# Moving the modulation products of layer 1, and a final norm in the token layout

**Profiler page.** How to read it: one execution, slowest core, us unless ns; L and a number is a source line. 1 busy time by engine, 2 the same in 40 slices (tenths; PEclk the granted TensorE clock), 3 DMA queues, 4 the chain that set the end, 5 groups by cost and what they waited for, 6 DMA issues and landing times.

```text
span 2978.6 us, 51068 instructions
## 1 busy us (share of the span) xinstructions
PE 2846.6 (96%) x15596; PEld 2561.4 (86%) x15596; DVE 2033.5 (68%) x3656; ACT 1197.0 (40%) x1579; POOL 650.1 (22%) x293
## 2 busy tenths in 40 slices
PE   6888999999999999999989899999999999999998
PEld 4558999989999888888879799999999988888886
DVE  3444698998898455555565639999989945555555
ACT  2344333335555333333342433333555533333333
POOL 0300345553343100000000005555434320000000
PEclk8799999999999999999999999999999999999999
DMA  8423878764777777777734245555477777777774
GB/s 271 167 78 97 227 223 234 225 200 142 204 208 211 226 225 224 224 226 224 226 118 127 78 137 166 171 168 159 146 208 204 209 220 227 223 227 225 225 225 128
DMA packets 477953, 569.92 MB, mean 191 GB/s; under 512 B 46584, under 2 KB 407316, under 8 KB 477844
## 3 DMA queue, kind: packets, MB, share of 16 engines
q1 hardware_dynamic: 477556, 568.43, 63.9%
q10 hardware_dynamic: 288, 0.13, 0.0%
HBM read 466.05 MB, written 102.37 MB: 191 GB/s over the span
## 4 chain that ended last, share of the span: by engine, by line
issue 66%; PE 19%; POOL 12%; SPq 1%; DVE 1%; POOLq 0%; ACT 0%; DMA 0%; DVEq 0%; ACTq 0%
PE PS L1200 17%; POOL ULO L689 11%; SPq L460 1%; POOL AR L676 0%; POOLq L686 0%; SPq L442 0%; PE PS L1024 0%; PE PS L1026 0%; PE PS L1025 0%; PE PS L994 0%; DMA RAW<-in_peer_v_dram 0%; PE PS L1263 0%; POOL AR L683 0%; POOL AR L681 0%; DMA RAW<-in_a_in_w_dram 0%
## 5 line engine op out<-in xcount | busy, mean ns | idle before, releaser
L689 POOL TENSOR_TENSOR ULO<-UT,UHI 128x1024 fp32r<-128x1024 f32 x256 | 626.2, 2446 | 1662.4 <-ACT UHI L854 1662.4
L1174 PE MATMUL PS<-HH,UHI 128*128 128x384 f32 x2048 | 699.9, 342 | 15.9 <-POOL ULO L689 15.9
L1176 PE MATMUL PS<-HH,ULO 128*128 128x384 f32 x2048 | 687.4, 336 | 0.0
L1175 PE MATMUL PS<-HL,UHI 128*128 128x384 f32 x2048 | 686.7, 335 | 0.0
L1537 DVE STREAM_TRANSPOSE UT<-URAW 128x1024 f32<-128x1024 f32 x256 | 568.6, 2222 | 149.4 <-ACT UHI L854 60.3
L854 ACT ACTIVATE UHI<-UT 128x1024 fp32r<-128x1024 f32 x256 | 271.1, 1060 | 710.2 <-PE PS L1176 669.2
L1358 DVE TENSOR_TENSOR WLO<-RAW,WHI 128x1024 fp32r<-128x1024 f32 x322 | 394.5, 1225 | 232.9 <-ACT WHI L737 232.0
L1200 PE MATMUL PS<-WHI,EHI 128*128 128x512 f32 x1536 | 473.2, 389 | 2.5 <-DVE WLO L1358 2.5
L1200 PE MATMUL PS<-WLO,EHI 128*128 128x512 f32 x1536 | 472.9, 389 | 0.0
L1200 PE MATMUL PS<-WHI,ELO 128*128 128x512 f32 x1536 | 472.8, 389 | 0.0
L1174 PEld LDWEIGHTS PS<-HH,UHI 128*128 128x128 f32 x2048 | 386.3, 189 | 30.2 <-issue 20.4
(11 more groups left out here) (179 smaller groups left out, 2706.4 us busy)
## 6 DMA issues: line engine op xcount, KB each, us to landing
URAW<-in_peer_u_dram SPq DMA_DIRECT2D x1024, 128.0 KB, 3.0
RAW<-in_peer_v_dram SPq DMA_DIRECT2D x256, 512.0 KB, 4.2
gelu_dram<-GEL SPq DMA_DIRECT2D x256, 192.0 KB, 2.0
AR<-gates_dram SPq DMA_DIRECT2D x128, 384.0 KB, 3.5
SIN_<-gelu_dram SPq DMA_DIRECT2D x256, 192.0 KB, 3.1
gates_dram<-AR SPq DMA_DIRECT2D x80, 512.0 KB, 3.6
MODR<-in_mod_w_dram SPq DMA_DIRECT2D x96, 256.0 KB, 3.4
RAW<-in_peer_wq_dram SPq DMA_DIRECT2D x32, 512.0 KB, 3.9
```

Source lines behind the costliest of these rows:

```text
L689: pool.tensor_tensor(ULO[k][:, :], UT[:, k, :], UHI[k][:, :].bitcast(F32), ALU.subtract).then_inc(s_ulo, 1)
L1174: nc.tensor.matmul(PS[:, k, 0:T], UHI[k][:, cols], HH[:, c_, :], start=c_ == 0, stop=False)
L1175: nc.tensor.matmul(PS[:, k, 0:T], UHI[k][:, cols], HL[:, c_, :], start=False, stop=False)
L1176: ins = nc.tensor.matmul(PS[:, k, 0:T], ULO[k][:, cols], HH[:, c_, :], start=False, stop=c_ == KC - 1)
```

**Timings so far.**

| what | value |
|---|---|
| median of three runs | 2986.87 us |
| the profiled execution, its span | 2980.34 us, 2978.6 us |
| busy share of TensorE, VectorE, ScalarE, GpSimd | 96%, 68%, 40%, 22% |
| granted TensorE clock over the execution | 0.981 |
| 320 to 673 us (layer 0's first score tiles): TensorE and VectorE busy of 353 us | 345.86, 318.97 us |
| 1760 to 2096 us (layer 1's): TensorE and VectorE busy of 336 us | 331.14, 309.08 us |
| a VectorE operation on 128x1024 (L1358), mean | 1225 ns |
| from the last VectorE copy's end (2974.46 us) to the end of the span | 4.1 us |
| DMA in most slices of the `V` stage: busy share, rate | 0.7 to 0.8, 223 to 227 GB/s |
| a 512 KB load of `V`, from issue to landing, median | 4.2 us |

**Reference program.**

```python
for l in range(DEPTH):                                    # DEPTH = 2
    mp = jnp.split(jax.nn.silu(c_ctx) @ mod_w[l] + mod_b[l], 6, axis=-1)
    ms = [m[:, None, :] for m in jnp.split(jax.nn.silu(c) @ mod_w[l] + mod_b[l], 6, axis=-1)]
    hp = modulate(rms_norm(xp, norm1_g[l]), mp[0], mp[1])  # x * (1 + scale) + shift
    ...                                                    # layer 0: attention and pooling; layer 1: gated convolution
    xp = xp + mp[2] * yp
    hp = modulate(rms_norm(xp, norm2_g[l]), mp[3], mp[4])
    xp = xp + mp[5] * peer(hp, peer_wq[l], peer_subkeys[l], peer_u[l], peer_v[l])
    ...                                                    # the same for xs with ms
y_prompt = rms_norm(xp, final_g)
y_sample = rms_norm(xs, final_g)
```

**Change tried.**

- Four more blocks of layer 1's products (24 to 27) go into attention, and attention's blocks are issued behind the transposes of the probabilities instead of behind the next scores. Blocks 28 to 31 go behind the mean of squares of norm 1, 32 to 37 behind that of norm 2, 38 to 43 ahead of `c_out`, 44 to 47 behind norm 3. None is left in the score stage.
- Blocks 32 to 38 are loaded in the third quarter of layer 0's `V` stage, half a block (512 KB) behind each pair of tiles; blocks 39 to 45 between the weights of `c_in`; 46 and 47 between those of `c_out`. The loads of blocks up to 30 are issued ahead of `a_out`'s units 2 to 7.
- VectorE turns the rows at new places: row 5 in attention, 6 behind it, 7 behind norm 1, 8 behind norm 2, 9 and 10 ahead of `c_out`, 11 behind norm 3.
- In layer 1's `V` stage `xT` is transposed into token layout (24 transposes, with 24 copies by ScalarE), and the gate and the final weight are spread over 128 partitions. After the last `V` tile VectorE multiplies PSUM by the gate and adds, ScalarE squares with a running sum and takes the root, VectorE refines and scales, and the tiles are stored.

```diff
-        LATE1 = ((16,), (17,), (18, 19), (), (20, 21), (22, 23))
+        LATE1 = ((16,), (17, 18, 19), (20, 21), (22, 23), (24, 25), (26, 27))
+        FRONTB = 32
+        GAP = {1: range(28, 32), 2: range(32, 38), "c_out": range(38, 44), 3: range(44, 48)}
...
                 mpe.mark(f"t{b}", ins)
+                for m in LATE1[b]:
+                    late_mod(m)
...
                     scores(b + 2)
-                for m in LATE1[b]:
-                    late_mod(m)
...
                 if l:
+                    for b in GAP[2]:
+                        late_mod(b)
                     project("c_in", 2 * KC)
+                    for b in GAP["c_out"]:
+                        late_mod(b)
                     pe.wait_ge(s_hlo, 3 * KC + 4)
                     project_out("c_out")
                 norm(2 * l + 1)
+                for b in GAP[2 * l + 1]:
+                    late_mod(b)
...
                         s_tile(t // 2, t % 2)
-                        b = products_beside(l, t)
-                        if b is not None:
-                            next_mod(b)
...
-                    v_loads(q * quarter, (q + 1) * quarter)
+                    if l == 0 and q == 2:
+                        sp.wait_ge(s_glast[QUARTERS - 1], 16)
+                        for i in range(q * quarter, (q + 1) * quarter):
+                            v_load(i, i % 2)
+                            n, kk = divmod(i - q * quarter, 2)
+                            if n < 7:
+                                load_mod(FRONTB + n, kk)
+                    else:
+                        v_loads(q * quarter, (q + 1) * quarter)
...
+                if l:
+                    pe.wait_ge(s_gel, P * LAYERS + 2)
+                    for k in range(KC):
+                        v_tile(k + 1, 0)
+                        v_tile(k + 1, 1)
+                        if k >= 2:
+                            pe.wait_ge(s_xbe, k - 1)
+                        for tile in range(TT):
+                            ins = nc.tensor.transpose(PS[:, k % 2, tile * P:tile * P + P], xT[:, k, tile * P:tile * P + P], IDENT[:, :])
+                        ins.then_inc(s_xb, 1)
...
+            for tile in range(TT):
+                act.wait_ge(s_xf, tile + 1)
+                nc.scalar.activation(FSQ, XF[:, tile, :], ACT.Square, scale=1.0 / 32, accum_out=FMS[:, tile:tile + 1]).then_inc(s_fms, 1)
+                act.wait_ge(s_fms, 2 * tile + 1)
+                nc.scalar.activation(FRT[:, tile:tile + 1], FMS[:, tile:tile + 1], ACT.Abs_reciprocal_sqrt, bias=EPST[:, :]).then_inc(s_fms, 1)
...
+            for tile in range(TT):
...
+                own.do(V.tensor_tensor(XF[:, tile, :].rearrange("p (a b) -> p a b", a=2), PS[:, 2 + 2 * tile:4 + 2 * tile, :],
+                                       GB[:, min(tile, 1), :].rearrange("p (a b) -> p a b", a=2), ALU.mult))
+                V.tensor_tensor(XF[:, tile, :], XF[:, tile, :], XS[:, tile, :], ALU.add).then_inc(s_xf, 1)
+            for tile in range(TT):
+                finish(tile)
```

More of the change, by code:

```diff
@@ L76 @@
 SLOTS = 4
[L79 to L94, removed]
 S_LEVEL1, S_LEVEL2 = 18, 6
@@ L190, in build_step @@
         TABLE = sb("TABLE", [P, 1])
+        EPST = sb("EPST", [P, 1])
+        GROW = sb("GROW", [P, 2, KC])
         MEAN1 = sb("MEAN1", [P, P])
@@ L216, in build_step @@
         XS = ar(0, TT, D)
-        HOMES = [MODR[:, 0, :, :], MODR[:, 1, :, :], UT[:, :, :], URAW[:, :, :, :].rearrange("p a b c -> p a (b c)")]
-        HOMES += [ar(3072 + 2048 * i, 2, D) for i in range(4)]
+        WIDE = [MODR[:, 0, :, :], MODR[:, 1, :, :], UT[:, :, :], URAW[:, :, :, :].rearrange("p a b c -> p a (b c)")]
+        WIDE += [ar(3072 + 2048 * i, 2, D) for i in range(4)]
+        HOMES = [[w[:, 0, :], w[:, 1, :]] for w in WIDE[:SLOTS]]
+        HOMES += [[ar(at, D), ar(at + D, D)] for at in (3072, 9216, 11264, 4352, 6400)]
         Z = ar(0, 10, T)
@@ L266, in build_step @@
         YA = ar(3844, 386)
-        YT = ar(3072, KC, T)
-        YTOK = ar(6144, TT, D)
+        GB = ar(8192, 2, D)
+        FG = ar(10240, D)
+        XF = ar(11264, TT, D)
+        FSQ = ar(14336, D)
+        FMS, FRT, FNT = (ar(15360 + 4 * i, 4) for i in range(3))
         PS = ctx.enter_context(nc.psum_tensor("PS", [P, 8, 512], F32))
         GD = nc.dram_tensor("gates_dram", [LAYERS, P // 2, P, HALVES, 2 * HALF], F32, kind="Internal").ap()
+        GR = nc.dram_tensor("gate_rows", [2, D], F32, kind="Internal").ap()
         SD = nc.dram_tensor("gelu_dram", [LAYERS, P, P, T], F32, kind="Internal").ap()
@@ L290, in build_step @@
         early_in = [sem(f"early_in{i}") for i in range(EARLY * PARTS)]
-        mod_in = [sem(f"mod_in{i}") for i in range(SLOTS)]
-        next_in = [sem(f"next_in{i}") for i in range(2)]
+        mod_in = [sem(f"mod_in{i}") for i in range(9)]
         s_mrow = sem("s_mrow")
@@ L332, in build_step @@
         s_vtile, s_yd = sem("s_vtile"), sem("s_yd")
+        s_eps = sem("s_eps")
         s_at = sem("s_at")
         s_cm = sem("s_cm")
-        s_yt, s_ytr, s_ye = sem("s_yt"), sem("s_ytr"), sem("s_ye")
+        s_grow, s_rows = sem("s_grow"), sem("s_rows")
+        s_xb, s_xbe = sem("s_xb"), sem("s_xbe")
+        s_xf, s_fms = sem("s_xf"), sem("s_fms")
         s_out = sem("s_out")
@@ L346, in build_step, with transfers, landed @@
         LATE0 = range(12, 16)
-        LATE1 = ((16,), (17,), (18, 19), (), (20, 21), (22, 23))
-        def bank_of(row):
[L352 to L356, removed]
+        LATE1 = ((16,), (17, 18, 19), (20, 21), (22, 23), (24, 25), (26, 27))
+        FRONTB = 32
+        GAP = {1: range(28, 32), 2: range(32, 38), "c_out": range(38, 44), 3: range(44, 48)}
+        HOME_OF = {b: b % SLOTS for b in range(EARLYB, FRONTB)}
+        HOME_OF.update(zip(range(FRONTB, 48), (4, 0, 1, 2, 3, 5, 6, 0, 1, 2, 3, 5, 7, 8, 0, 1)))
+        def transfers(b):
+            return 1 if b < FRONTB - 1 else 2
+        def landed(b):
+            return 16 * sum(transfers(a) for a in HOME_OF if a <= b and HOME_OF[a] == HOME_OF[b])
+        def bank_of(row):
+            return (5, 6, 7, 1, 7, 7, 7, 2, 5, 6, 7, 2)[row]
         pe_names = ["hm", "kv", "ktok", "rot", "s0", "s1"]
@@ L388, in s_tiles @@
                 step(i, 1)
-        NORM_BANK = (2, 0, 2, 0, 2)
+        NORM_BANK = (2, 0, 2, 0)
         def filled(stage, pair):
@@ L407, in _ @@
                     (R_N2, norm2_g.rearrange("l (p k) -> p l k", k=KC)),
-                    (R_FIN, final_g.rearrange("(a p k) -> p a k", a=1, k=KC)),
                     (R_CTX, c_ctx.rearrange("(a p k) -> p a k", a=1, k=KC)),
@@ L428, in mod_rows @@
                 return mod_w[l, :, seg * D:seg * D + D].rearrange("(p k) m -> p k m", k=KC)[:, 2 * part:2 * part + 2, :]
[L430 to L433, removed]
             sp.dma_start(XS[:, 0, :], x_prompt[0, :, :]).then_inc(s_x, 16)
@@ L441, in _ @@
             for b in range(EARLYB):
-                sp.dma_start(HOMES[b], mod_rows(b)).then_inc(early_in[b], 16)
+                sp.dma_start(WIDE[b], mod_rows(b)).then_inc(early_in[b], 16)
             def unit_free(n):
@@ L450, in load_late_mod, with load_mod @@
                     sp.wait_ge(s_mrow, b - 7 if b < 12 else b - 3)
-                    sp.dma_start(HOMES[b % SLOTS], mod_rows(b)).then_inc(mod_in[b % SLOTS], 16)
+                    sp.dma_start(WIDE[b % SLOTS], mod_rows(b)).then_inc(mod_in[b % SLOTS], 16)
+            def load_mod(b, kk):
+                sp.dma_start(HOMES[HOME_OF[b]][kk], mod_rows(b)[:, kk, :]).then_inc(mod_in[HOME_OF[b]], 16)
             def load_q(u):
@@ L499, in _ @@
                 load_a_out(u)
-            load_late_mod(LATE0[-1] + 1, FRONTB)
+            load_late_mod(LATE0[-1] + 1, FRONTB - 1)
             for u in range(2, KC):
                 load_a_out(u)
+                if u < 4:
+                    sp.wait_ge(s_mrow, FRONTB - 4)
+                    load_mod(FRONTB - 1, u - 2)
             def load_u(l, t, k):
@@ L536, in _ @@
                     wc = c_in_w[0, :, :]
-                    with sp.Fori(0, 4) as i:
+                    pieces = [(b, kk) for b in range(39, 46) for kk in range(2)]
+                    for i in range(4):
                         for q in range(6):
@@ L543, in _ @@
                                          .rearrange("(p k) m -> p k m", k=KC)).then_inc(raw_in[q % 2], 16)
[L544 to L547, removed]
+                            if q in ((3, 4, 5), (1, 2, 4, 5), (1, 2, 4, 5), (1, 2, 4))[i]:
+                                b, kk = pieces.pop(0)
+                                sp.wait_ge(s_mrow, 38)
+                                load_mod(b, kk)
+                    for u in range(KC):
+                        unit_free(UNIT0["c_out"] + u)
+                        sp.dma_start(RAW[:, u % 2, :], c_out_w[0, u * P:u * P + P, :]).then_inc(raw_in[u % 2], 16)
+                        if u in (3, 4, 5, 6):
+                            sp.wait_ge(s_mrow, 44)
```

(125 more changed lines are left out.)

**Forecast.** TensorE was taken to bound layer 0's first score tiles, busy 345.86 of 353 us. Score tiles -27, attention's blocks and clock -4, tail -10 and late weights +3 gave -38 us: 2949 us, range 2938 to 2964 us.

**Outcome.** Change in run time: -1.7%.

The kernel now takes 2935.18 us, the median of four runs (2933.71 to 2937.61), against 2986.07 us before: a ratio of 0.9834, with a 95% interval from 0.982 to 0.9847. That is 50.9 us less. The forecast was 38 us less, 2949 us with 2938 us as the lower bound: the direction was right and the gain was larger than the range allowed.

A forecast was written before the change was run, and what follows sets the result against it.

The forecast's parts named there:

- The forecast, 27 us: Layer 0's first score tiles: 347.4 us against layer 1's 319.7 us without the products, so about 27 us less.
- the tail: After the last `V` tiles: 28.6 us falls to some 15 us; 10 us gained after 3 us for transposes.
- the new transposes in layer 1's `V` stage: Twenty-four transposes in the V stage were to cost about 3 us, leaving 10 us of the tail's gain.
- the term for attention: Attention's eight earlier blocks leave the path and busier gaps keep the clock up: 4 us gained for both.
- The allowance of 3 us for late weights: Layer 0's V stage, third quarter: 512 KB more per pair of tiles; 3 us added for late weights.
- the 0.77 of the forecast: DMA busy share taken for layer 0's V stage, near 0.77 at about 225 GB/s, with 64 GB/s to be added.
- The opposite outcome: V stage and c_in: 14 MB not absorbed, 65 us waiting less 41 us gains, giving 3011 us; slower: 0.03.

**Why the forecast had the direction right and the gain too small.**

The kernel went from 2986.1 to 2935.2 us, 50.9 us less. The main cause is that 24 blocks of products left a stage in which TensorE was busy nearly all the time: layer 0's first 72 score tiles fell from 347.4 to 319.6 us, 27.8 us. With 22 of the 24 blocks' loads left out but all products in place that stage still took 347.3 us, so it was TensorE's time and not the loads. The forecast, 27 us, came from layer 1's tiles, which had no products beside them and took 319.7 us. That step held to within a microsecond, and VectorE gave none of it back.

The second largest part was the tail. The forecast let it fall from 28.6 to 15 us and counted 3 us for the new transposes in layer 1's `V` stage. It fell from 28.6 to 13.9 us, and the `V` stage grew by 6.2 us, from 524.4 to 530.6. The net is 8.5 us, where 10 were counted. This is read from the two traces; no run changed the tail alone. Of the growth, 1.3 us are longer waits for VectorE, 3.0 us in place of 1.7. Behind one of them, of 2.1 us, TensorE ran at half speed for over 3 us, with pairs of products of 1.05 us in place of 0.62, which cost about 1.7 us. That leaves about 3 us for the transposes, as counted. In a trace of another kernel with the same tail, in which the clock stayed at 1.00 there, the stage took 528.3 us.

The step that failed is the term for attention, which was far too small, and what it mis-sized is the granted clock. "The eight blocks that attention already had leave the path as well, and busier gaps should keep the clock up: I count a gain of 4 us for both." The 4 us were not worked out from rows. Attention became 11.0 us shorter (80.6 to 69.6 us) against the profiled execution of before, and 13.2 us against a longer one, while its clock went from 0.72 to 0.88. With attention's twelve blocks put back behind the next scores the kernel took 2945.8 us. With them still there, on the path, and useless products in the waits, it took 2935.46 us, as with the blocks in the waits (2935.18 us). And useless products alone, put into the kernel before, made it 9.8 us faster (2986.33 to 2976.49 us). So work in the waits makes the gain through the clock; that it was wanted work, taken off the path, shows no further gain in these runs. The score products of attention show why: 48 matmuls took 515 ns each after idle waits and 385 ns with the waits filled, and single batches of them 5.49 us at a clock of 0.50 and 2.86 us at 1.00.

The levels are the two that TensorE has, 1.2 and 2.4 GHz. The Trainium skill's page "TensorE: Matmul & The Clock Gate", section "What's actually happening", says of this that "the default state is throttled, and activity releases the throttle". The 5.49 and 2.86 us agree with it, and so does the gain from work whose result is thrown away. The profile of before had the price in sight. Attention stood at a clock of 0.72, and like batches of score products took 5.49 and 2.86 us in it:

```profile
126.28 5.49 PE L1098 MATMUL PS<-AR 64*128 64x384 f32 x12
152.72 2.86 PE L1098 MATMUL PS<-AR 64*128 64x384 f32 x12
```

An estimate from these numbers: a mean of 0.72 between 0.5 and 1 puts 56% of the stretch at half speed. If TensorE's 60 us of busy time are shared in the same way, full speed would save about 17 us of them, as much as all the waits there (16.5 us), where the forecast counted 4 us.

A second part of the shortfall lies in what the sum was set against. The profiled execution of before took 2980.3 us, and its median was 2986.1. Unchanged, the kernel ran between 2979.5 and 2993.6 us, and a trace of a longer execution had 2.8 us more ahead of attention and 2.2 us more in it, each at a lower clock, with the first 72 score tiles of each layer unchanged. So part of what a usual execution of before loses at half speed is not in the first trace: against that trace the stretches add up to 44.3 us, against the longer one (span 2985.7 us) to 51.4 us. That the spread is the clock's is shown for these stretches of one long execution; what decides it from one execution to the next was not settled. With useless products in attention's waits seven runs spread over 5.5 us, where twelve of the kernel before beside them spread over 12.7 us.

The allowance of 3 us for late weights was not needed. The half blocks beside layer 0's `V` tiles raised the rate there to 285 GB/s, at a DMA busy share of 0.84. TensorE was busy 115.0 of 115.0 us in that quarter. In `c_in` its longest wait for weights stayed at 2.0 us. The stretch from the first `V` product to `c_out` took 654.6 us, 2.4 us more than in the first trace of before and no more than in the longer execution. That stage of the kernel before had a share of 0.73 at 224 GB/s, less than the 0.77 of the forecast; in proportion to the bytes it would have come to 0.93, so the share grew by less. The opposite outcome, a slower kernel because 14 MB are not absorbed, did not come about.

The 20 blocks in the gaps of the norms and ahead of `c_out` cost nothing that shows: from the start of the mean of squares to the next projection norms 1 and 3 took 12.1 us before and after, norm 2 from its transposes on 15.5 us, and the gap ahead of `c_out` stayed at 6.0 us. Yet the stretch from `a_out` to layer 0's query projection became 2.3 us longer, 129.0 in place of 126.7 us. Most of that is the clock again. In the query projection TensorE waits 2.3 us for VectorE's low part of the weights, before as after; over the 10 us behind this wait the clock was 1.00 before and 0.83 after. It was 0.83 there too in the kernel before with useless products in attention, which has no new products in norm 1 and whose stretch took 128.4 us. The like happened behind the 2.0 us wait in `c_in`. All stretches but the 72 tiles, attention, the tail and layer 1's `V` stage sum to 3.0 us more against the first trace of before, and to 1.6 us less against the longer one.

In sum, from the longer trace of before to that of after: the 72 tiles -27.9 us, attention -13.2, tail -14.8, layer 1's `V` stage +6.1, all else -1.6, which is -51.4 us. From the first trace they are -27.8, -11.0, -14.7, +6.2 and +3.0, which is -44.3 us. Forecast were -27, -4, -13, +3 and +3 in the same order, -38 us.

**What to carry to other kernels.**

Where a twin of a stage runs without the work in question, take the price from it: here it was right to a microsecond. Where a stretch shows a clock well below 1, price the clock first, by comparing the same instructions at either level in the trace, and only then the waits: work moved into idle waits of TensorE can shorten what runs after it, and a few spare products are a quick test of how much there is to get. Before setting a sum of stretches against a median, look where the profiled execution stands among the runs.

**What was not expected of the hardware.**

- Useless work made a kernel faster: 96 products of 256 columns, busy for 12.5 us in a traced execution, took 9.8 us off 2986.33 us, with nothing else changed.
- Like waits were followed by either level. In attention of the kernel after, behind two waits of 2.62 us, the same six products ran at a clock of 1.00 and of 0.60:

```profile
145.24 2.76 PE L1146 MATMUL PS<-AR 128*64 128x512 f32 x6 [2.62 <-ACT AR L823]
171.40 4.46 PE L1146 MATMUL PS<-AR 128*64 128x512 f32 x6 [2.62 <-ACT AR L823]
```

- Three single waits for VectorE between long stretches of work, of 2.3, 2.0 and 2.1 us in the kernel after, were each followed by some microseconds at half speed; the same waits of the kernel before, of 2.3, 2.0 and 1.7 us, were not. The third of them, in layer 1's `V` stage, before and then after:

```profile
2435.61 0.73 PE L1200 MATMUL PS<-WHI,EHI 128*128 128x512 f32 x2 [1.69 <-DVE WLO L1358]
2436.18 0.63 PE L1200 MATMUL PS<-WLO,EHI 128*128 128x512 f32 x2
...
2400.21 0.90 PE L1225 MATMUL PS<-WHI,EHI 128*128 128x512 f32 x2 [2.08 <-DVE WLO L1384]
2400.91 1.05 PE L1225 MATMUL PS<-WLO,EHI 128*128 128x512 f32 x2
```

What decides between the two levels is not shown by these runs.

- One kernel on one core spread over 12 us of 2986 us from execution to execution; the one long execution that was traced had 6.6 of its 7.1 us extra in stretches with a lower clock (ahead of attention, in it, and in norm 2), and none in the first 72 score tiles of a layer.
